# A hybrid decoder layer on eight cores: the first slot loaded tile by tile, parameters on another queue, TensorE run before the data

## The chip, the cores and the metric

One Trainium2 chip, all eight cores; each core computes 64 of the 512 rows of the output. The time is device time in microseconds of the slowest core. The engines are called TensorE (PE in the rows), VectorE (DVE), ScalarE (ACT), GpSimd (POOL) and SyncE (SP); a q behind a name is that engine's DMA queue.

## What is computed

One layer of a decoder, in f32, with 2048 channels:

```python
u = rms_norm(x, attn_norm)
gq, gk, gv, gg, ga, sq, sk, sv = split_cols(u @ w_in)      # 512,512,1024,1024,16,1024,128,128 columns
o_gla = gla_group(gq, gk, gv, gg, ga, ...)                 # gated linear attention, 4 heads, chunks of 64
o_swa = swa_sink_group(sq, sk, sv, sinks, positions)       # window of 128, 16 heads, rotary, sinks
h = x + concat([o_gla, o_swa]) @ w_out
h = h + conv_ffn(rms_norm(h, ffn_norm), ...)               # (silu(conv3(x@w_gate)) * (x@w_up)) @ w_down, 5632 wide
y = rms_norm(h, final_norm)
```

The weights are 2048 x 4368, 2048 x 2048 and three of 2048 x 5632 or its transpose. Each core reads all of them, about 200 MB.

## The kernel before

Each core works on its 64 rows and, for the keys, on a window of 512 rows that ends with them. There is no exchange between cores. The weights come as 1 MB slots: a slot holds four contraction tiles (QC = 4) of 128 rows by 512 columns, so that a partition receives 2 KB for each tile and 8 KB for a slot. A list, `LOADS`, names every load in order: x and weight slot 0, x and weight slot 1, x and weight slot 2, x and weight slot 3, then the weight slots. x has four slots of the same size, 128 channels by 512 rows for each tile. Each load goes to a place in a ring (`RING`), seven places at first and more as other buffers fall free. SyncE walks through the list, waits for the place to be free (`slots_used`, for a weight slot: TensorE has used it) and issues the DMA. `raw_loaded` has a semaphore for each ring place, and `LOAD_COUNT` says which count of it a load brings.

The numbers are multiplied in two parts. For a contraction tile of x, ScalarE writes a high part times the norm's gain (L712, `uT_hi`, a copy to the matmul's rounded type, with the gain from the parameters as its scale), and VectorE writes the rest, x times gain minus the high part (L981, `uT_lo`). For a weight piece, ScalarE writes the high part (L700, `whi`), and VectorE the rest in place of the raw weights (L973, `low_...`). TensorE then does three matmuls for each product: high with high (L1307), low with high (L1309) and high with low (L1308). In slot 0 a weight piece is one tile, in slots 1 to 3 it is two. The first four slots are the keys of the linear attention: each tile is twelve matmuls, four heads by three, 128 columns of weights against 512 rows of the window. So slot 0 is tiles 0 to 3, and slot 1 starts with tile 4.

After the four tiles of an x slot ScalarE squares the slot (L718), and GpSimd adds the four squares into `square_sums` (L579 to L583), for the norm's mean. ScalarE's squares of slot 1 and later wait for GpSimd's sums of the slot before.

In slot 0 the first tile is loaded ahead of the rest. SyncE issues, in this order: x tile 0 (L537, 256 KB), the parameters (L543, 107 KB), weight tile 0 (L537), the other three x tiles in one DMA (L541, 768 KB), the other three weight tiles (L541), then slot 1's x (L550) and weights (L545) and, behind them, three small constants. ScalarE and VectorE wait for `par_loaded` before the first tile. ScalarE's first activation has the table load ahead of it, behind the wait for x tile 0. GpSimd sets constants at the start: `set_ready` reaches 2 when `ones`, a tile of 128 x 128 ones, is set. TensorE's first instruction is the first matmul of tile 0. It uses PSUM banks 0 to 3 in slots 0 to 3; bank 7 is first written by the sums of squares, after tile 15.

After the keys come narrow slots (W_SM), the window's queries (W_SQ), the rest of the projections, the attention stages, W_out and the FFN's groups. All run in the order of TensorE's slots; stages that turn or mix something are placed between tiles by number (`between`). `swa_turn`, which turns the softmax's probabilities, is such a stage, and is the first place after the start where TensorE waits.

Of the kernel before, what the change touches and what calls it, by code (L numbers as in the profile page):

```python
# [25 lines left out]
P = 128  # L26
# [131 lines left out]
    RING.append(min((r for r, (frm, before) in HOLDS.items() if frm <= _w < before), key=lambda r: _filled.get(r, -1)))  # L158
    _filled[RING[-1]] = _d
LOAD_OF = {what: d for d, what in enumerate(LOADS)}  # L160
LOAD_COUNT = [sum(r == RING[d] for r in RING[:d + 1]) for d in range(len(LOADS))]
SLOT_BEFORE = [max((e for e in range(d) if RING[e] == RING[d]), default=None) for d in range(len(LOADS))]


# [25 lines left out]
def build(nc, xw, xt, xq_in, pos, wsm, ws, wa_in, wau_in, par_in, cst_in, sinks, final_norm, out):  # L190
# [161 lines left out]

    raw_loaded = {r: sem("raw_loaded_" + r) for r in HOLDS}
    hi_done, lo_done, w_used = sem("hi_done"), sem("lo_done"), sem("w_used")
    x_hi, x_lo, x_sq, sq_added = sem("x_hi"), sem("x_lo"), sem("x_sq"), sem("sq_added")
    uq_ready = sem("uq_ready")
    par_loaded, cst_loaded, pos_loaded, sink_loaded, wau_loaded = (
# [6 lines left out]
    wa_loaded, wa_hi, wa_lo, alow_ready = sem("wa_loaded"), sem("wa_hi"), sem("wa_lo"), sem("alow_ready")  # L364
    sv_turned, sv_ready = sem("sv_turned"), sem("sv_ready")
    keep_ready = sem("keep_ready")
    x_first, w_first = sem("x_first"), sem("w_first")
    sin_in, sin_out, trig_ready = sem("sin_in"), sem("sin_out"), sem("trig_ready")
    log_decay, tails_ready = sem("log_decay"), sem("tails_ready")
    z_done, z_abs, z_min, z_exp, z_ln, decay_ready, e_key, e_query, ke_ready = (  # L370
# [109 lines left out]
    @block.sync  # L480
    def _(sp):
        def wait_place(slot):

            if slot.startswith("early"):

                slots_used(sp, W_SQ)
            elif slot == "sums":

                sp.wait_ge(e_key, 1)
                sp.wait_ge(e_query, 2)  # L490
            elif slot == "decay":

                sp.wait_ge(qe_ready, 1)
            elif slot == "rope":

                sp.wait_ge(q_ready, 2)
            elif slot == "query":

                slots_used(sp, W_XT)
            elif slot == "scored":  # L500

                slots_used(sp, W_GV)
            elif slot in ("late0", "late1"):

                slots_used(sp, W_WIDE)
            elif slot == "keys":

                slots_used(sp, W_WIDE)
                sp.wait_ge(sc_done, 2)
            elif slot == "turned":  # L510

                slots_used(sp, W_FFN)
            elif slot == "gated":

                sp.wait_ge(go_ready, 2)
            elif slot == "mixed":

                sp.wait_ge(mix_turned, 4)

        firsts = []  # L520
        for d, (kind, n) in enumerate(LOADS):
            before = SLOT_BEFORE[d]
            if before is not None:

                was, m = LOADS[before]
                if was == "x":
                    sp.wait_ge(x_lo, QC * (m + 1))
                    sp.wait_ge(x_sq, m + 1)
                else:
                    slots_used(sp, m + 1)  # L530
            else:
                wait_place(RING[d])
            to = raw[RING[d]]
            if n == 0:

                src, first, tile = (xw[0], x_first, WT) if kind == "x" else (ws[0], w_first, NW)
                sp.dma_start(to[:, 0:tile], src[:, 0:tile]).then_inc(first, 16)  # L537
                firsts.append((to[:, tile:], src[:, tile:], raw_loaded[RING[d]]))
                if kind == "w":
                    for rest, frm, landed in firsts:  # L540
                        sp.dma_start(rest, frm).then_inc(landed, 16)  # L541
                elif d == 0:
                    sp.dma_start(par[:, :], par_in).then_inc(par_loaded, 16)  # L543
            elif d == 3:
                sp.dma_start(to[:, :], ws[1]).then_inc(raw_loaded[RING[d]], 16)  # L545
                sp.dma_start(cst[:, :], cst_in).then_inc(cst_loaded, 16)
                sp.dma_start(raw_a[:, :, :].rearrange("p k r -> p (k r)"), wa_in).then_inc(wa_loaded, 16)
                sp.dma_start(wau[:, :], wau_in).then_inc(wau_loaded, 16)
            elif kind == "x":
                sp.dma_start(to[:, :], xw[n]).then_inc(raw_loaded[RING[d]], 16)  # L550
            elif W_XT <= n < W_GV:
                sp.dma_start(to[:, :], xt[n - W_XT]).then_inc(raw_loaded[RING[d]], 16)
            elif W_SM <= n < W_SQ:
                sp.dma_start(to[:, 0:QC * SMALL], wsm[n - W_SM]).then_inc(raw_loaded[RING[d]], 16)
            else:
                sp.dma_start(to[:, :], ws[n - 4 * (n >= W_SM) - 4 * (n >= W_GV)]).then_inc(raw_loaded[RING[d]], 16)
        sp.wait_ge(y_dve, 2)
        sp.dma_start(out[:, 2 * NW:], xq[0:OWN, 2 * NW:]).then_inc(stored, 16)
        sp.wait_ge(stored, 16)
# [129 lines left out]
    def _(act):  # L689
        step = stepper(act, act_step)  # L690

        def split_hi(p):

            if p == 0:
                act.wait_ge(w_first, 16)
            else:
                wait_load(act, ("w", PIECES[p][0]))
            if FREE_AFTER[p]:
# [1 line left out]
            act.activation(piece(whi, p), piece(raw, p), ACT.Copy).then_inc(hi_done, 1)  # L700


        act.wait_ge(par_loaded, 16)
        for j in range(4):
            chunk = raw[RING[LOAD_OF["x", j]]]
            for c in range(QC):
                kt = QC * j + c
                if kt == 0:
                    act.wait_ge(x_first, 16)
                else:  # L710
                    wait_load(act, ("x", j))
                act.activation(uhi[:, kt, :], chunk[:, WT * c:WT * c + WT], ACT.Copy,  # L712
# [591 lines left out]
    def _(pe):  # L1304
# [240 lines left out]
        def between(s, w, c):  # L1545
# [39 lines left out]
            if w >= W_FFN + 4 and c == QC - 1:  # L1585
# [3 lines left out]
                if j == 0:  # L1589
                    if kind == "gate":  # L1590
                        turn_gate(b)
                    elif kind == "up":
                        turn_up(b)

        for w in range(NSLOT):
            slot(w)

# [77 lines left out]
```

## Time and profile before

| | us |
|---|---|
| three runs | 668.14, 667.21, 692.6; median 668.14 |
| profiled execution | 666.88 |
| its span on the slowest core, core 3 | 665.0 |
| spans of cores 0 to 7 | 663.4, 659.9, 664.8, 665.0, 660.6, 660.0, 662.3, 660.9 |
| TensorE busy | 600.3 (90%) |
| VectorE, ScalarE, GpSimd busy | 385.3, 344.1, 101.8 |
| moved by DMA | 201.96 MB, mean 304 GB/s |

A span runs from the first to the last instruction of a core. The profile shows the slowest core unless another is named. The times in the rows count from the start of that core's span. In a timeline, a row has the start, the duration, the engine, the line, the operation, what it writes and reads, how many were merged, and in brackets how long the engine was idle before it and what ended the wait. A matmul's duration runs to its last result, and matmuls overlap in the pipeline: what one costs in a series is the distance between starts.

### The profile page before, as it was taken

Reading aid. Unit: us, or ns where it says so; the run is one execution under the profiler, and the core shown is the slowest. Engines: PE = TensorE matmul, PEld = TensorE weight load, DVE = VectorE, ACT = ScalarE, POOL = GpSimd, SP = SyncE. Lnnn points to the kernel's source line nnn. Section 1 sums busy time; section 2 is a strip of 40 time slices with the busy share of each in tenths; the row PEclk is TensorE's granted clock in tenths of the full one; section 3 lists DMA queues with packets and bytes.
Section 4 is the critical chain, followed back from the end, with each engine's and each line's share of the span. In section 5 each row is a group of like instructions: output and inputs, shape, how many; then the busy total and the mean of one; then the engine's idle time right before and its main releaser. Section 6 shows DMA issues by size and latency. Waiting matters only on the chain.

```text
span 665.0 us, 6555 instructions; the slowest of 8 cores (659.9 to 665.0 us)
## 1 busy us (share of the span) xinstructions
PE 600.3 (90%) x2488; PEld 370.8 (56%) x2488; DVE 385.3 (58%) x449; ACT 344.1 (52%) x399; POOL 101.8 (15%) x78
## 2 busy tenths in 40 slices
PE   3999999999998989999998989898987898978954
PEld 2788733347997555354564646464542636454543
DVE  2896314044686776646556666555645648354784
ACT  3752052154687575546464646363635555263774
POOL 1672116710002000200101010101010100001032
PEclk9999999999997999999999999898998999978998
DMA  8955699589698999999999999999999999999951
GB/s 251 340 188 185 230 323 343 208 268 330 219 327 271 313 319 344 340 343 340 340 333 346 345 337 339 339 342 343 340 342 341 335 344 342 338 338 336 336 181 32
DMA packets 28864, 201.96 MB, mean 304 GB/s; under 512 B 3294, under 2 KB 3550, under 8 KB 4894
## 3 DMA queue, kind: packets, MB, share of 16 engines
q1 hardware_dynamic: 28496, 200.07, 89.0%
q0 software_dynamic: 256, 1.20, 0.7%
q8 instruction: 20, 0.33, 0.2%
q10 hardware_dynamic: 80, 0.26, 0.2%
q14 instruction: 12, 0.10, 0.1%
HBM read 201.00 MB, written 0.52 MB: 303 GB/s over the span
## 4 chain that ended last, share of the span: by engine, by line
PE 58%; DMA 12%; ACT 11%; DVE 9%; issue 8%; POOL 1%; SPq 0%; POOLq 0%; ACTq 0%; DVEq 0%
PE ps L1408 17%; DMA raw_keys<-ws 5%; PE ps L1426 5%; PE ps L1418 5%; PE ps L1307 5%; PE ps L1308 5%; PE ps L1309 5%; DMA raw_late<-ws 5%; PE ps L1356 4%; PE ps L1368 4%; ACT whi L700 4%; ACT whi_extra L700 3%; DVE low_own L973 3%; PE ps L1362 2%; DVE conv L1201 2%
## 5 line engine op out<-in xcount | busy, mean ns | idle before, releaser
L973 DVE TENSOR_TENSOR low_own<-raw_own,whi 128x1024 fp32r<-128x1024 f32 (+2 forms) x46 | 64.0, 1407 | 40.6 <-ACT whi L700 40.5
L653 POOL TENSOR_TENSOR silu<-silu,rstd_bcast 128x256 f32<-128x256 f32 x11 | 25.3, 2298 | 342.2 <-ACT silu L863 342.2
L700 ACT ACTIVATE whi<-raw_own 128x1024 fp32r<-128x1024 f32 (+2 forms) x46 | 53.2, 1167 | 37.8 <-PE ps L1309 23.1
L1408 PE MATMUL ps<-raw_own,query_rows 128*66 128x512 f32 x160 | 71.7, 596 | 0.0
L1426 PE MATMUL ps<-whi,hiddenT 128*128 128x512 f32 x88 | 41.5, 472 | 16.2 <-DVE hiddenT L1218 16.2
L973 DVE TENSOR_TENSOR low_own<-raw_own,whi_extra 128x2048 fp32r<-128x2048 f32 (+1 forms) x19 | 41.3, 2179 | 24.9 <-ACT whi_extra L700 24.9
L1408 PEld LDWEIGHTS ps<-raw_own,query_rows 128*66 128x66 f32 x160 | 22.1, 140 | 43.4 <-issue 43.1
L1307 PE MATMUL ps<-uT_hi,whi 128*128 128x512 f32 (+1 forms) x96 | 35.2, 367 | 10.6 <-DVE low_own L973 10.6
L1418 PE MATMUL ps<-whi,ub 128*128 128x512 f32 x88 | 35.8, 407 | 0.0
L1309 PE MATMUL ps<-uT_lo,whi 128*128 128x512 f32 (+1 forms) x96 | 34.9, 363 | 0.0
L700 ACT ACTIVATE whi_extra<-raw_own 128x2048 fp32r<-128x2048 f32 (+1 forms) x19 | 34.3, 1809 | 0.0
L1418 PE MATMUL ps<-low_own,ub 128*128 128x512 f32 x80 | 33.9, 424 | 0.0
L1418 PE MATMUL ps<-whi_last,ub 128*128 128x512 f32 x44 | 20.7, 470 | 14.1 <-DVE low_own L973 7.1
L1426 PEld LDWEIGHTS ps<-whi,hiddenT 128*128 128x128 f32 x88 | 18.8, 213 | 25.1 <-DVE low_own L973 18.6
L973 DVE TENSOR_TENSOR low_own<-raw_own,whi_last 128x2048 fp32r<-128x2048 f32 (+1 forms) x15 | 29.9, 2002 | 2.3 <-ACT whi_last L700 2.3
L848 ACT ACTIVATE up_rows<-ps 128x512 f32<-128x512 f32 x11 | 6.5, 595 | 45.2 <-PE ps L1418 45.2
L973 DVE TENSOR_TENSOR low_mixed<-raw_mixed,whi 128x2048 fp32r<-128x2048 f32 x6 | 13.8, 2292 | 27.7 <-ACT whi L700 27.7
L1308 PE MATMUL ps<-uT_hi,low_own 128*128 128x512 f32 (+1 forms) x80 | 28.7, 358 | 0.0
L1426 PE MATMUL ps<-low_own,hiddenT 128*128 128x512 f32 x72 | 28.3, 393 | 0.0
L973 DVE TENSOR_TENSOR low_decay<-raw_decay,whi 128x2048 fp32r<-128x2048 f32 (+1 forms) x7 | 13.9, 1986 | 23.6 <-ACT whi L700 23.5
L1307 PEld LDWEIGHTS ps<-uT_hi,whi 128*128 128x128 f32 x96 | 18.6, 193 | 15.4 <-DVE low_own L973 11.7
L981 DVE SCALAR_TENSOR_TENSOR uT_lo<-raw_own,params,uT_hi 128x512 fp32r<-128x512 f32 x16 | 19.1, 1222 | 13.2 <-ACT uT_hi L712 13.2
(357 smaller groups left out, 1452.9 us busy)
## 6 DMA issues: line engine op xcount, KB each, us to landing
raw_own<-ws SPq DMA_DIRECT2D x87, 1024.0 KB, 19.3
raw_late<-ws SPq DMA_DIRECT2D x18, 1024.0 KB, 31.2
raw_decay<-ws SPq DMA_DIRECT2D x11, 1024.0 KB, 24.9
raw_sums<-ws SPq DMA_DIRECT2D x10, 1024.0 KB, 23.2
raw_scored<-ws SPq DMA_DIRECT2D x10, 1024.0 KB, 27.4
raw_keys<-ws SPq DMA_DIRECT2D x9, 1024.0 KB, 28.5
raw_gated<-ws SPq DMA_DIRECT2D x9, 1024.0 KB, 29.8
raw_mixed<-ws SPq DMA_DIRECT2D x8, 1024.0 KB, 31.5
```

Of the source, the lines that this page charges most:

```text
L653: pool.tensor_tensor(sg[:, :, :], sg[:, :, :], rB2[:, 0:OWN].rearrange("p (o t) -> p o t", o=1) .broadcast_to([P, 4, OWN]), ALU.mult).then ...
L700: act.activation(piece(whi, p), piece(raw, p), ACT.Copy).then_inc(hi_done, 1)
L973: dve.tensor_tensor(piece(low, p), piece(raw, p), piece(whi, p).bitcast(F32), ALU.subtract).then_inc(lo_done, 1)
L981: dve.scalar_tensor_tensor(out=ulo[:, kt, :], in0=chunk[:, WT * c:WT * c + WT], scalar=par[:, R_ATTN + kt:R_ATTN + kt + 1], in1=uhi[:, kt, ...
L1307: pe.matmul(dst, a[0], b[0], start=first, stop=False, skip_group_check=True)
L1308: pe.matmul(dst, a[1], b[0], start=False, stop=False, skip_group_check=True)
L1309: return pe.matmul(dst, a[0], b[1], start=False, stop=last, skip_group_check=True)
L1356: ins = pe.matmul(ps[7 - g][0:Q, :], uf[:, kt, :], unsplit(w, c), start=kt == 0, stop=kt == KT - 1, skip_group_check=True)
L1368: ins = pe.matmul(ps[5 - g][0:Q, :], uf[:, kt, :], unsplit(w, c), start=kt == 0, stop=kt == KT - 1, skip_group_check=True)
L1408: ins = pe.matmul(ps[0][0:Q, :], uf[:, kt, :], unsplit(w, c), start=first, stop=last, skip_group_check=True)
L1418: ins = pe.matmul(ps[1][:, :], ub[:, kt, :], part, start=first and n == 0, stop=last and n == 1, skip_group_check=True)
L1426: ins = pe.matmul(ps[4 + j][:, :], hT[:, b % 2, c, :], part, start=b == 0 and c == 0 and n == 0, stop=b == FB - 1 and c == QC - 1 and n == ...
```

## The change

Slot 0 is loaded as eight DMAs of one tile each, x and weights in turn, each with a semaphore of its own. The parameters are issued by ScalarE. ScalarE does a small activation once the ones are set, in front of its wait for the parameters. TensorE does twelve matmuls of the ones by the ones into bank 7 before its first slot; their result is not used. As slot 0's two loads no longer count on `raw_loaded`, `LOAD_COUNT` leaves the first two loads out.

```diff
-LOAD_COUNT = [sum(r == RING[d] for r in RING[:d + 1]) for d in range(len(LOADS))]
+LOAD_COUNT = [sum(r == RING[d] for r in RING[2:d + 1]) for d in range(len(LOADS))]
...
+    table_in = sem("table_in")
...
-    x_first, w_first = sem("x_first"), sem("w_first")
+    x_tile, w_tile = [sem(f"x_tile{c}") for c in range(QC)], [sem(f"w_tile{c}") for c in range(QC)]
...
-        firsts = []
...
             if n == 0:
 
-                src, first, tile = (xw[0], x_first, WT) if kind == "x" else (ws[0], w_first, NW)
-                sp.dma_start(to[:, 0:tile], src[:, 0:tile]).then_inc(first, 16)
-                firsts.append((to[:, tile:], src[:, tile:], raw_loaded[RING[d]]))
                 if kind == "w":
-                    for rest, frm, landed in firsts:
-                        sp.dma_start(rest, frm).then_inc(landed, 16)
-                elif d == 0:
-                    sp.dma_start(par[:, :], par_in).then_inc(par_loaded, 16)
+                    first_x = raw[RING[LOAD_OF["x", 0]]]
+                    for c in range(QC):
+                        at = slice(NW * c, NW * c + NW)
+                        sp.dma_start(first_x[:, at], xw[0][:, at]).then_inc(x_tile[c], 16)
+                        sp.dma_start(to[:, at], ws[0][:, at]).then_inc(w_tile[c], 16)
...
-            if p == 0:
-                act.wait_ge(w_first, 16)
+            if PIECES[p][0] == 0:
+                act.wait_ge(w_tile[PIECES[p][1]], 16)
...
+        act.dma_start(par[:, :], par_in).then_inc(par_loaded, 16)
+
+        act.wait_ge(set_ready, 2)
+        act.activation(junk[:, 0:1], ones[0:Q, 0:1], ACT.Copy).then_inc(table_in, 1)
+        act.wait_ge(table_in, 1)
         act.wait_ge(par_loaded, 16)
         for j in range(4):
             chunk = raw[RING[LOAD_OF["x", j]]]
             for c in range(QC):
                 kt = QC * j + c
-                if kt == 0:
-                    act.wait_ge(x_first, 16)
+                if j == 0:
+                    act.wait_ge(x_tile[c], 16)
...
+        pe.wait_ge(set_ready, 2)
+        for _ in range(12):
+            pe.matmul(ps[7][:, 0:P], ones[:, :], ones[:, :], start=True, stop=True)
+
         for w in range(NSLOT):
             slot(w)
```

## Rows read from the trace of the kernel before

**Rows 1.** The page's busy times (part 1) and its DMA slices (part 2).
```profile
PE 600.3 (90%) x2488; PEld 370.8 (56%) x2488; DVE 385.3 (58%) x449; ACT 344.1 (52%) x399; POOL 101.8 (15%) x78
...
DMA  8955699589698999999999999999999999999951
```

**Rows 2.** Stretches: length, busy time by engine, clock, DMA share, GB/s; core 3.
```profile
4.00:9.00 5.00, 0.00 (x0) 0.00 (x0) 1.15 (x2) 2.64 (x3) 0.00 (x0) 1.00 0.98 300
...
40.00:60.00 20.00, 20.00 (x100) 16.75 (x99) 16.70 (x21) 5.70 (x8) 11.10 (x7) 1.00 0.43 154
424.00:640.00 216.00, 191.36 (x651) 110.41 (x650) 125.49 (x121) 112.01 (x99) 13.20 (x6) 0.94 0.99 336
```

**Rows 3.** Timeline of TensorE: two rows of core 7, one of core 3.
```profile
22.70 0.50 PE L1307 MATMUL ps<-uT_hi,whi 128*128 128x512 f32 x1 [0.23 <-DVE low_own L973]
...
202.05 1.16 PE L1320 MATMUL ps<-consts,prob 66*128 66x66 f32 x15 [2.73 <-ACT prob L773]
...
203.86 2.02 PE L1320 MATMUL ps<-consts,prob 66*128 66x66 f32 x16 [2.76 <-ACT prob L773]
```

**Rows 4.** Timeline of ScalarE in slot 0, core 3.
```profile
5.23 1.28 ACT L712 ACT_TABLE_LOAD   x1 [5.23 <-DMA raw_own<-xw]
...
7.93 0.63 ACT L700 ACTIVATE whi<-raw_own 128x512 fp32r<-128x512 f32 x1 [0.68 <-DMA raw_own<-ws]
...
14.41 0.63 ACT L700 ACTIVATE whi<-raw_own 128x512 fp32r<-128x512 f32 x1 [1.27 <-DMA raw_own<-ws]
```

**Rows 5.** Timeline of TensorE, core 3: tiles 0, 1, 3, 4; `spread_rstd`.
```profile
9.34 0.80 PE L1307 MATMUL ps<-uT_hi,whi 128*128 128x512 f32 x1 [9.34 <-DVE low_own L973]
...
14.20 0.63 PE L1309 MATMUL ps<-uT_lo,whi 128*128 128x512 f32 x1
...
15.83 0.50 PE L1307 MATMUL ps<-uT_hi,whi 128*128 128x512 f32 x1 [0.99 <-DVE low_own L973]
...
23.91 0.39 PE L1309 MATMUL ps<-uT_lo,whi 128*128 128x512 f32 x1
24.52 0.50 PE L1307 MATMUL ps<-uT_hi,whi 128*128 128x512 f32 x1 [0.22 <-DVE low_own L973]
...
63.28 1.05 PE L1444 MATMUL ps<-diag,ones 128*128 128x128 f32 x8
```

**Rows 6.** Timelines of ScalarE, VectorE and GpSimd ahead of and behind tile 4.
```profile
17.23 1.91 ACT L718 ACTIVATE x_squares<-raw_own 128x2048 f32<-128x2048 f32 x1
...
20.95 1.07 ACT L700 ACTIVATE whi<-raw_own 128x1024 fp32r<-128x1024 f32 x1 [0.59 <-DMA raw_own<-ws]
...
22.15 2.31 DVE L973 TENSOR_TENSOR low_own<-raw_own,whi 128x1024 fp32r<-128x1024 f32 x1
...
26.75 1.21 DVE L973 TENSOR_TENSOR low_own<-raw_own,whi 128x1024 fp32r<-128x1024 f32 x1
...
23.46 2.15 POOL L583 TENSOR_TENSOR square_sums<-square_sums,x_squares 128x512 f32<-128x512 f32 x1
```

**Rows 7.** SP's issues, with landings: parameters (L543), x slots 1 to 3 (L550).
```profile
1.20 0.42 SPq L543 DMA_DIRECT2D params<-par  x1
3.07 1.33 SPq L550 DMA_DIRECT2D raw_own<-xw  x1
...
params<-par SPq DMA_DIRECT2D x1, 107.0 KB, 4.2
...
DMA to landing us min/median/max: 14.6/17.7/22.0
```

**Rows 8.** Timeline of TensorE behind two waits, cores 6 and 4.
```profile
511.42 0.76 PE L1426 MATMUL ps<-whi,hiddenT 128*128 128x512 f32 x1 [2.83 <-DVE hiddenT L1218]
...
514.12 0.56 PE L1426 MATMUL ps<-whi,hiddenT 128*128 128x512 f32 x1
...
582.90 0.47 PE L1426 MATMUL ps<-whi,hiddenT 128*128 128x512 f32 x1 [2.19 <-DVE hiddenT L1218]
583.20 0.40 PE L1426 MATMUL ps<-low_mixed,hiddenT 128*128 128x512 f32 x1
```

**Rows 9.** Core 7's span and clock.
```profile
core 7: 660.9 us, clock 0.967
```

## The prediction

> **What bounds the kernel now.** I read the page's head first: TensorE is busy 600 of 665.0 us, and the DMA slices stand at 9 nearly everywhere [rows 1]. So two resources can set the end, and I asked of each stretch which one does. In the stretches view the DMA engines are full from 4 us on, with 300 GB/s in the next five microseconds; from 40 to 60 us they are busy for 0.43 only, since slots wait for TensorE; from 424 to 640 us they are at 0.99 and 336 GB/s [rows 2]. The start is thus bound by arrivals, the middle by TensorE, the FFN by transfers.
>
> Would a microsecond won at the start reach the end? On core 7 the matmul of contraction tile 4 starts at 22.70 and the turn of the probabilities at 202.05; on core 3, 24.52 [rows 5] and 203.86 [rows 3]. The difference is 179.35 and 179.34 us, on cores whose starts lie 1.8 us apart. So whatever shifts tile 4's start shifts everything up to 204 us by the same amount. Slots come free with TensorE there, so the transfers move along too; from then on the bytes left are fixed and the engines are full, so the shift should stay to the end. The question becomes: **when does tile 4 start?**
>
> The first 25 us, engine by engine. ScalarE loads its table at 5.23, after the first x tile has landed; the weight tile lands at 7.93, and the last three weight tiles at 14.41 [rows 4]. TensorE's twelve matmuls of tile 0 start from 9.34 to 14.20, one each 0.44 us (512 columns: the 1.2 GHz level); it waits 0.99 us for tile 1, then starts 36 from 15.83 to 23.91, one each 0.23 us (the 2.4 GHz level), and waits 0.22 us for tile 4 [rows 5]. The clock column says 1.00 even for such stretches, so I take the level from the pitch.
>
> What releases tile 4 is not the first slot's data. ScalarE's squares of slot 0 run until 19.1, slot 1's weights land at 20.95 with ScalarE idle before them, the high part takes 1.07, and VectorE's low part takes 2.31 from 22.15 to 24.46, while GpSimd adds squares; the next such low part, with GpSimd idle, takes 1.21 [rows 6].
>
> **The change, part by part.**
>
> *Table and parameters.* The table load of 1.28 us [rows 4] moves ahead of the data. It takes 1.28 off the path to the first matmul, but the first weight tile lands at 7.93, 0.68 after ScalarE is idle, so only the larger of the two waits goes. Parameters leave SP's queue: one issue of 0.42 us [rows 7] less ahead of the first weight tile. Their issue is new on ScalarE; the nearest row is SP's 0.42, done long before 5 us, cost 0 because ScalarE has nothing to do until data come. If they land late, ScalarE and VectorE both wait. Before they took 4.2 us from issue [rows 7], so about 5.0, still ahead of x. The tiny activation and its wait: some 0.2 us, hidden the same way. First matmul: weight tile at about 7.5, plus 0.63 and 0.7 (from 7.93 the way to 9.34 took 1.41 [rows 4, 5]), gives 8.9 instead of 9.34.
>
> *Tile by tile.* Eight transfers of 256 KB replace four. The bytes of slot 0 are the same, so the last pair still lands near 14.4, and the pairs between at 9.8 and 12.1. With 1.4 us behind each landing, tiles 1, 2, 3 are ready at 11.2, 13.5, 15.8, not 15.8, 17.0, 18.3. One tile is 12 matmuls: 2.73 us at 0.227. At the upper level throughout TensorE does tile 0 from 8.9, runs on, and has done tile 3 at 19.8. That is 4.7 us earlier than today's 24.5, and it gains nothing by itself, as tile 4 is late next.
>
> *SP's queue.* Slot 1's x is issued at 3.07 today [rows 7]. Eight issues stand ahead of it instead of five, each 0.42 and a few hundredths between, so it goes out near 4.5 and its weights near 5.9 (today 4.45). Slot 1's x lands 14.6 us after its issue [rows 7], at 17.7; the engines have been full since 4 us [rows 2], so the issue is hidden behind bytes already queued. Cost of the later issue: 0, and 1.4 if that cover were absent. What smaller rows cost isn't separable in a row: the nearest are 300 GB/s from 4 to 9 us, where many rows are short, and 336 in the FFN, where nearly all are of 8 KB [rows 2]. 1.57 MB more in short rows take 5.2 us at the one and 4.7 at the other: bounds 0 and 0.5 us later for slot 1. I take 0.2, nearer to none, since today's first slot is short rows in part already.
>
> The Trainium skill, DMA: Bandwidth & Descriptors, section Bandwidth, speaks against the split: it wants transfers of at least 1 MiB for 75% of peak. By that rule the first slot would come far slower than today. The measured stretch, where the first transfers are of 768 KB or less and the engines still move 300 GB/s [rows 2], doesn't agree with it for queued transfers.
>
> *Squares move up.* With the last pair at 14.4 ScalarE does the squares of slot 0 from 15.1 to 17.0 instead of 17.2 to 19.1. Slot 1's x is there at 17.7, its two high parts end at 19.0, VectorE's before 21. The weights land at 21.15, high part until 22.2. GpSimd's four additions start 2.2 us earlier, and would end at 23.4 instead of 25.6 [rows 6]. So the low part takes between 1.21 and 2.31; I take 1.5: tile 4 at 23.7 instead of 24.52. **Gain 0.8 us**, with ends at 1.2 (uncontended, weights on time) and -0.4 (contended, 0.5 late). Behind it, the next low part ends at 27.96, 2.0 us before TensorE needs it: the slack bears 0.8.
>
> *TensorE kept running.* Twelve f32 matmuls, two records each. Eight such records took 1.05 us [rows 5], so 24 take 3.2 us at the upper level and 6.3 at the lower. They start near 1.2, when the ones are set, and end between 4.4 and 7.5, before any data. Cost 0: TensorE has no other work. Worth: at most 11 matmuls x 0.21 = 2.3 us of tile 0, all of it in front of the wait for tile 4. So 0 too.
>
> Sum: 666.88 us (profiled execution; span 665.0 and 1.9 around it) - 0.8 = 666.1. The median shown is 668.14, 1.3 above the profiled execution, and the lowest 667.21. I put the forecast for a median between: **666.7 us**.
>
> **The rivals.**
>
> *A. The lower clock comes back at tile 4 (slower than before).* The wait of 0.22 us at 24.5 becomes one of 1.5 to 3.9 us, because tiles 1 to 3 finish early. What follows such waits: after 2.83 us idle on core 6 the matmuls run at the lower level from 511.42 to 514.12, seven of them; after 2.19 us on core 4 the pitch is 0.23 at once [rows 8]. Reading every TensorE wait of the eight cores in this way, all 29 between 2.3 and 5.5 us (2.83 is one, core 3's 2.76 at 203.86 another [rows 3]) are followed by the lower level, at once or a few matmuls on, 23 between 0.95 and 1.5 us by none, and those near 2.2 by either. Seven matmuls cost 7 x 0.2 = 1.4 us and stand on the path, since TensorE has no idle time behind tile 4 until 201. Result: 666.7 + 1.4 = 668.1; with eleven, 668.9. It decides where the wait is as long as those 29. For it: at the upper level from tile 0 on, the wait is 23.7 - 19.8 = 3.9. Against it: the warm-up may end 2 to 4 us before the data, so that tile 0 runs low again by the same rows (up to 2.3 us lost); tile 3 then ends near 22.0 and the wait is 1.7. The part that keeps TensorE warm would be what makes this loss.
>
> *B. Slot 1 lands later.* SP's issues or the short rows delay it by 1.4 + 0.5 us at worst: landing at 22.85, tile 4 at 22.85 + 1.07 + 1.21 + 0.1 = 25.2, or at 26.3 with a contended low part. That is 0.7 to 1.8 us later than now, against 667.5 for no shift in the same terms: 668.2 to 669.3. Against it: full engines from 4 us on.
>
> *C. All of it arrives.* If slot 1 came 1.5 us earlier since no large transfer stands between the pairs, tile 4 would be at 22.2, slack then stops it at 2.0: 665.5. Nothing in the rows moves its bytes forward, so it is unlikely.
>
> *D. The front doesn't matter.* If the full transfers of the FFN [rows 2] absorb the shift, the time stays at 666.7 + 0.8 = 667.5. For it: core 7 is 1.8 us ahead of core 3 at tile 4 and its span is 4.1 us shorter [rows 9], so the late stages scatter more than the front does. Against it: bytes are fixed and the engines never rest.
>
> **How the numbers follow.** Forecast 0.38, A 0.27, B 0.08, C 0.07, D 0.20. The centres run from 665.5 to 669.3; the shown undisturbed runs spread over 1.3 us, which goes on both sides: range 664.4 to 669.6. A change of 2% is 13.3 us, about what can be told from no change here; no case comes near it. Faster by over 2%: 0.01, within 0.98, slower 0.01.
>
> **What would show it.** Right: first matmul near 8.9, ScalarE's table load before 3 us, slot 1's weights within 0.7 us of 20.95, tile 4 between 23.3 and 24.2, and the turn of the probabilities 179.3 us behind it. A shows as a pitch of 0.43 in the matmuls after tile 4's start and a difference of over 180 to the turn. B shows in the landing of slot 1's weights. The forecast is wrong if tile 4 starts before 22.5, or if the shift at 204 us isn't found at the end.

## The result: slower by 0.6%

The changed kernel takes 670.96 us (median of 20 executions), the kernel before 667.05 us beside it. The ratio is **1.006, with a 95% interval of 1.0046 to 1.0074**. The forecast was 666.7 us, the range 664.4 to 669.6: wrong in size and, since the interval excludes 1, in direction. The profiled execution of after took 670.28 us against 666.88.

Two runs of the same changed kernel on other chips gave 1.0101 [1.0056, 1.0146] and 1.0034 [1.0013, 1.0056]. So the sign holds; the size may depend on the chip. Some executions of either kernel take some per cent longer, with cores at a lower granted clock; the ratios leave them out.

The page of the changed kernel, first line, busy times of TensorE and the DMA slices:

```profile
span 668.5 us, 6608 instructions; the slowest of 8 cores (658.6 to 668.5 us)
...
PE 606.4 (91%) x2512; PEld 375.4 (56%) x2512; DVE 382.1 (57%) x449; ACT 343.7 (51%) x400; POOL 99.7 (15%) x78
...
DMA  7983589869689899999999999999999999999961
GB/s 146 315 271 129 189 274 331 339 185 328 245 278 343 273 329 334 343 348 348 342 336 329 346 344 348 341 325 344 345 349 342 325 335 347 345 342 338 344 242 31
```

TensorE is 6.1 us busier than in [rows 1], 5.1 of them in its 24 new records, and the first slice (16.7 us) moves 146 GB/s. Reading one core hides what happened. Span and clock of all cores:

```profile
core 0: 662.2 us, clock 0.964
core 1: 667.8 us, clock 0.964
core 2: 668.4 us, clock 0.959
core 3: 658.6 us, clock 0.971
core 4: 668.5 us, clock 0.961
core 5: 662.6 us, clock 0.969
core 6: 658.6 us, clock 0.968
core 7: 660.8 us, clock 0.966
```

In the pairs of neighbours 0/1, 2/3 and 4/5 one core is 5.6 to 9.8 us behind the other. The timelines show the split at once (us; "weights of slot 1" is the start of their high part, which waits for the landing; "turn" that of the probabilities):

| core | first matmul | weights of slot 1 | turn | turn before |
|---|---|---|---|---|
| 0 | 9.94 | 18.44 | 201.74 | 203.66 |
| 1 | 10.81 | 27.21 | 210.21 | 202.26 |
| 2 | 10.42 | 27.48 | 211.07 | 204.93 |
| 3 | 8.20 | 18.38 | 200.82 | 203.86 |
| 4 | 11.94 | 28.02 | 212.45 | 204.49 |
| 5 | 10.31 | 19.47 | 202.09 | 203.57 |
| 6 | 7.93 | 19.37 | 201.43 | 204.41 |
| 7 | 10.40 | 21.13 | 203.74 | 202.05 |

Before, slot 1's weights landed at 19.46 to 22.59 us on the eight cores. Now cores 0, 3, 5 and 6 are 0.9 to 2.7 us earlier than they were, core 7 is 1.7 later, and cores 1, 2 and 4 are 4.6 to 5.4 us later than the latest of before. The slowest core sets the time.

Stretches 2 to 8, 8 to 14 and 424 to 640 us (columns as in [rows 2]), core 4 and then its neighbour, core 5:

```profile
2.00:8.00 6.00, 4.17 (x22) 3.98 (x21) 0.00 (x0) 0.67 (x2) 1.09 (x2) 1.00 0.78 103
8.00:14.00 6.00, 2.06 (x5) 1.67 (x6) 2.01 (x3) 1.86 (x3) 0.00 (x0) 0.58 0.93 146
...
424.00:640.00 216.00, 193.56 (x670) 112.28 (x669) 128.12 (x129) 112.53 (x99) 13.16 (x6) 0.96 1.00 341
...
2.00:8.00 6.00, 4.58 (x22) 4.28 (x21) 0.00 (x0) 0.79 (x3) 1.09 (x2) 1.00 0.92 190
8.00:14.00 6.00, 3.69 (x9) 2.95 (x10) 4.76 (x7) 5.17 (x9) 0.00 (x0) 0.72 1.02 365
...
424.00:640.00 216.00, 189.53 (x654) 109.89 (x652) 127.34 (x123) 110.48 (x100) 16.06 (x7) 0.96 0.98 334
```

Read the last two columns together. From 8 to 14 us core 4's DMA engines are 0.93 busy, and yet they move 146 GB/s; core 5's move 365. **Busy engines are not full rate.** Before, the even cores had such a stretch too (121 to 134 GB/s from 2 to 8 us), but from 8 to 14 us they moved 292 to 317. In the FFN the late core moves 341 GB/s and the early one 334: 7 x 216 us is 1.5 MB, or 4.4 us at that rate. But in the stretch ahead of it, 212 to 424 us, it moved 334 and its neighbour 337, so the gain over both is 0.9 MB, 2.6 us. Between cores 4 and 5, 10.36 us at the turn become 5.9 us in the spans; between cores 2 and 3, with 342 and 335 GB/s in the FFN, 10.25 us become only 9.8.

ScalarE of core 4, the slowest:

```profile
0.75 0.41 ACTq L702 DMA_DIRECT2D params<-par  x1
1.19 1.28 ACT L705 ACT_TABLE_LOAD   x1 [1.19 <-PEq L1662]
...
9.69 0.72 ACT L716 ACTIVATE uT_hi<-raw_own,params 128x512 fp32r<-128x512 f32 x1 [7.01 <-DMA params<-par]
...
28.02 1.06 ACT L699 ACTIVATE whi<-raw_own 128x1024 fp32r<-128x1024 f32 x1 [2.37 <-DMA raw_own<-ws]
```

TensorE of core 4:

```profile
1.08 5.08 PE L1602 MATMUL ps<-ones 128*128 128x128 f32 x24 [1.08 <-POOL ones L565]
...
11.94 0.79 PE L1311 MATMUL ps<-uT_hi,whi 128*128 128x512 f32 x1 [5.78 <-DVE low_own L977]
...
30.39 0.80 PE L1311 MATMUL ps<-uT_hi,whi 128*128 128x512 f32 x1 [4.68 <-DVE low_own L977]
...
36.10 0.49 PE L1312 MATMUL ps<-uT_hi,low_own 128*128 128x512 f32 x1
36.43 0.39 PE L1313 MATMUL ps<-uT_lo,whi 128*128 128x512 f32 x1
...
212.45 1.22 PE L1324 MATMUL ps<-consts,prob 66*128 66x66 f32 x16 [2.73 <-ACT prob L777]
```

The table load is early, as meant, but the parameters release the first high part only at 9.69. TensorE's keep-busy matmuls end at 6.16, and it then waits 5.78 us. Tile 4 starts at 30.39 after a wait of 4.68, and its first 13 matmuls take 5.71 us, 0.44 apart: the 1.2 GHz level. At the 0.23 of [rows 5] they would take 2.99. From tile 4 to the turn it is 182.06 us, 2.7 more than the 179.35 of [rows 3].

### The profile page after: what moved, and what is told of

It is laid out like the page before. It is cut to its first block, busy times and chain, and to the rows that moved or that the text cites. A ratio compares the mean times of both kernels' runs of the same rounds, so it can differ in the third digit from the quotient of the medians.

```text
span 668.5 us, 6608 instructions; the slowest of 8 cores (658.6 to 668.5 us)
## 1 busy us (share of the span) xinstructions
PE 606.4 (91%) x2512; PEld 375.4 (56%) x2512; DVE 382.1 (57%) x449; ACT 343.7 (51%) x400; POOL 99.7 (15%) x78
## 4 chain that ended last, share of the span: by engine, by line
PE 58%; DMA 12%; ACT 10%; DVE 9%; issue 8%; SPq 2%; POOL 1%; POOLq 0%; ACTq 0%; DVEq 0%
PE ps L1412 17%; DMA raw_late<-ws 5%; PE ps L1422 5%; PE ps L1311 5%; PE ps L1312 5%; PE ps L1313 5%; DMA raw_scored<-ws 5%; PE ps L1360 4%; PE ps L1372 4%; PE ps L1430 4%; ACT whi L699 4%; ACT whi_extra L699 3%; DMA raw_own<-ws 2%; DVE low_own L977 2%; PE ps L1366 2%
## 5 line engine op out<-in xcount | busy, mean ns | idle before, releaser
L977 DVE TENSOR_TENSOR low_own<-raw_own,whi 128x1024 fp32r<-128x1024 f32 (+2 forms) x46 | 62.4, 1374 | 42.9 <-ACT whi L699 42.8
L985 DVE SCALAR_TENSOR_TENSOR uT_lo<-raw_own,params,uT_hi 128x512 fp32r<-128x512 f32 x16 | 17.6, 1131 | 18.7 <-ACT uT_hi L716 18.7
L699 ACT ACTIVATE whi_last<-raw_own 128x2048 fp32r<-128x2048 f32 (+1 forms) x15 | 24.9, 1672 | 1.7 <-PE ps L1313 0.9
```

Source lines behind the costliest of these rows:

```text
L977: dve.tensor_tensor(piece(low, p), piece(raw, p), piece(whi, p).bitcast(F32), ALU.subtract).then_inc(lo_done, 1)
L985: dve.scalar_tensor_tensor(out=ulo[:, kt, :], in0=chunk[:, WT * c:WT * c + WT], scalar=par[:, R_ATTN + kt:R_ATTN + kt + 1], in1=uhi[:, kt, ...
```

## Experiments

Ratios are to the kernel before on the same chip, with 95% intervals, from five rounds each. The landing of slot 1's weights and the rates are from each kernel's one profiled execution. The diffs show the lines that carry an edit, not all of it.

### One part at a time

**e1_no_tiles**: the changed kernel with slot 0's four loads as before.

```diff
-                    for c in range(QC):
-                        sp.dma_start(first_x[:, at], xw[0][:, at]).then_inc(x_tile[c], 16)
-                        sp.dma_start(to[:, at], ws[0][:, at]).then_inc(w_tile[c], 16)
+                sp.dma_start(to[:, 0:tile], src[:, 0:tile]).then_inc(first, 16)
+                ...
+                        sp.dma_start(rest, frm).then_inc(landed, 16)
```

> The changed kernel with slot 0 loaded as before (first tiles, then the rest in two DMAs of 768 KB); parameters on ScalarE's queue, early table and TensorE's twelve matmuls stay. Theory S (the split into eight short DMAs makes the start slower on some cores): ratio 1.000 +- 0.002 to the kernel before, slot 1's weights on the worst core by 23 us. Theory P (the parameters land late on the other queue, 9.7 us on the worst core): ratio 1.004 to 1.006, and landings of 8 to 10 us again. Theory W (TensorE's matmuls): also 1.004 or more.

**1.0007 [0.9984, 1.0030]**. Slot 1's weights at 18.84 to 22.66 us, latest turn 205.91.

**e2_tiles_only**: the kernel before with the eight tile loads, parameters second on SP, no early table, no keep-busy matmuls.

```diff
+                        sp.dma_start(first_x[:, at], xw[0][:, at]).then_inc(x_tile[c], 16)
+                        sp.dma_start(to[:, at], ws[0][:, at]).then_inc(w_tile[c], 16)
```

> The kernel before with nothing changed but slot 0 as eight DMAs of 256 KB, x and weights in turn; parameters second on SP's queue as before, no early table, no matmuls ahead. Theory S: ratio 1.005 to 1.007, a worst core whose slot 1 weights land at 26 to 28 us and which moves under 200 GB/s until 14 us. Theory P or W: ratio 1.000 +- 0.002 or a gain, tile 4 no later than before.

**0.9987 [0.9959, 1.0015]**. The profile has the pattern: slot 1's weights at 26.88, 25.88 and 24.95 us on cores 0, 4 and 6, at 18.83, 19.91 and 20.36 on their neighbours, latest turn 210.56. But the time did not rise. The pattern is not chance: over the executions timed the spans of neighbours differ by 5.1 us in the mean, against 2.5 in the kernel before beside it (standard errors 0.5 and 0.2). But the later core of a pair ends at 663.3 us in the mean, no later than before (663.8), and the earlier one at 658.1 instead of 661.4.

**e3_par_only**: the kernel before with the parameters on ScalarE's queue.

```diff
-                    sp.dma_start(par[:, :], par_in).then_inc(par_loaded, 16)
...
+        act.dma_start(par[:, :], par_in).then_inc(par_loaded, 16)
```

> The kernel before with nothing changed but the parameters, issued by ScalarE instead of SP. Theory S: ratio 1.000 +- 0.002, though the parameters may land at 7 to 9 us on a core whose start is slow. Theory P: ratio 1.004 or more, first matmul of the slow cores at 12 us instead of 10.7.

**1.0022 [0.9995, 1.0049]**. First high parts of x at 6.71 to 9.25 us, first matmul at 10.29 in the mean against 9.57 before; slot 1's weights not late (latest 21.79).

**e4_warm_only**: the kernel before with the twelve keep-busy matmuls.

```diff
+        for _ in range(12):
+            pe.matmul(ps[7][:, 0:P], ones[:, :], ones[:, :], start=True, stop=True)
```

> The kernel before with nothing changed but TensorE's twelve matmuls of ones ahead of slot 0. All landings as before. Theories S and P: ratio 1.000 +- 0.002, tile 4's start unchanged against slot 1's landing; tile 0 partly at either level of the clock. Theory W: ratio 1.004 or more.

**1.0018 [0.9991, 1.0044]**, latest turn 205.84. It waits 2.2 to 5.8 us before the first data in spite of them. No single part has a loss that its interval tells from none. The changed kernel itself was not run on this chip, so what it would have lost here isn't known.

### Combinations, and contiguous tiles

These four shared a chip whose cores were granted a clock of only 0.88 to 0.93 over the whole program, so they are read against each other rather than against the runs on other chips.

**a0_changed**: the changed kernel, not edited.

> The changed kernel as it is, beside the next three on one chip. Ratio 1.006 as measured, one core of most pairs with slot 1's weights at 25 to 28 us and its partner at 18 to 21, turn of the probabilities of the worst core at 210 us or later.

**1.0101 [1.0056, 1.0146]**; slot 1's weights at 25.98 to 27.44 us on cores 1, 3, 4 and 6, at 17.99 to 19.64 on the other four.

**f1_par_on_sp**: the parameters go back to SP, second in its queue.

```diff
-        act.dma_start(par[:, :], par_in).then_inc(par_loaded, 16)
+                        if c == 0:
+                            sp.dma_start(par[:, :], par_in).then_inc(par_loaded, 16)
```

> The changed kernel with only the parameters back on SP's queue, second as before. Theory S (the eight short DMAs alone make one core of a pair late): ratio 1.005 to 1.007 like the changed kernel. Theory SP (it takes both, the split and a second queue with very short rows): ratio 1.000 +- 0.002, the worst slot 1 landing a microsecond or two earlier than in the changed kernel.

**1.0057 [1.0012, 1.0102]**, slot 1's weights up to 25.86. So the loss doesn't need the parameters on the second queue.

**f2_tiles_par**: no early table load, no keep-busy matmuls.

```diff
-        act.activation(junk[:, 0:1], ones[0:Q, 0:1], ACT.Copy).then_inc(table_in, 1)
-        act.wait_ge(table_in, 1)
-            pe.matmul(ps[7][:, 0:P], ones[:, :], ones[:, :], start=True, stop=True)
```

> The changed kernel without the early table load and without TensorE's twelve matmuls: tile by tile and parameters on ScalarE's queue alone. Theory SP: ratio 1.006, the whole loss. Theory W (TensorE's matmuls or the table take part): ratio 1.000 to 1.002.

**1.0037 [0.9997, 1.0078]**, slot 1's weights up to 27.74, first matmul at 11.23 in the mean. Nor do the late slots need the table load or the keep-busy matmuls.

**f3_contiguous**: all four parts stay, but slot 0's x and weights are handed in tile by tile, each tile one block of 256 KB in inputs of its own.

```diff
-                        sp.dma_start(first_x[:, at], xw[0][:, at]).then_inc(x_tile[c], 16)
+                        sp.dma_start(first_x[:, at], x0[c]).then_inc(x_tile[c], 16)
```

> The changed kernel with slot 0's x and weights handed in tile by tile, so that each of the eight DMAs reads one contiguous 256 KB instead of 128 rows of 2 KB that lie 8 KB apart; the rows written stay 2 KB. Theory R (the scattered reads make the slow start): ratio 1.002 or less, the worst slot 1 landing below 23 us. Theory L (the length of the rows written, or the number of DMAs, makes it): ratio 1.006 and landings of 25 to 28 us again.

**0.9941 [0.9904, 0.9978]**: from a loss to a gain, with the number of transfers, their order and their bytes untouched. Slot 1's weights at 21.16 at the latest. So neither the eight issues nor the order costs the time, but how slot 0's source is read.

### Which property of the source

**g4_contiguous** is f3 again on another chip; **g3_contig_no_warm** leaves out its keep-busy matmuls; **g1_contig_only** has the contiguous tiles as its only change from before.

```diff
-            pe.matmul(ps[7][:, 0:P], ones[:, :], ones[:, :], start=True, stop=True)
```

> The kernel of f3_contiguous once more, as the reference for the next three on their chip. Ratio 0.994 +- 0.003; slot 1's weights on the worst core at 21 us.

**0.9982 [0.9966, 0.9997]**.

> The contiguous kernel without TensorE's twelve matmuls. Theory W0 (they are hidden by the wait for slot 1): same ratio as g4_contiguous to 0.002. If they cost through a lower clock at tile 4, this one is 1 to 2 us faster, with tile 4's wait shorter than 2 us; if they help, 1 us slower.

**0.9973 [0.9956, 0.9990]**: faster than the kernel before, and the keep-busy matmuls add nothing to it that the intervals show.

> The kernel before with slot 0 as eight contiguous DMAs, x and weights in turn, and nothing else of the change: parameters second on SP's queue, no early table, no matmuls. If the gain is that of the reads, ratio as g4_contiguous to 0.002; if parameters and table carry part of it, 0.002 to 0.003 above.

**1.0006 [0.9988, 1.0024]**; first matmul at 10.12 in the mean against 7.30 in g3, slot 1's weights by 21.86. The first weight tile comes late (in use at 10.48 us on core 1), so moving the parameters and the table load may help here. That isn't shown: the intervals of g1 and g3 touch, and on the cores that start late or stall (1, 2, 5 and 7) the positions, of which more below, took 30 to 46% of the engines' time from 2 to 8 us.

**g2_stride_10k**: the tiles' rows stay 2 KB, but the rows of slot 0 are handed in 10 KB apart instead of 8 KB, also in inputs of their own.

```diff
+    w0 = _np.ascontiguousarray(_np.pad(ws[0], ((0, 0), (0, NW))))
-                        sp.dma_start(to[:, at], ws[0][:, at]).then_inc(w_tile[c], 16)
+                        sp.dma_start(to[:, at], w0[:, at]).then_inc(w_tile[c], 16)
```

> The changed kernel, with slot 0's x and weights handed in with rows of 10 KB, of which the last 2 KB are not read: each of the eight DMAs reads 128 rows of 2 KB that lie 10 KB apart instead of 8 KB. Theory A (it is the distance of 8 KB, at which all of a DMA's rows fall on the same part of the memory): ratio below 1.002, worst slot 1 landing below 23 us, as with contiguous tiles. Theory G (any gap between the rows costs): ratio 1.006 or more, landings of 25 to 28 us as in the changed kernel.

**1.0002 [0.9979, 1.0025]**, slot 1's weights by 23.24. That spoke for the 8 KB distance as the cause, but the changed kernel hadn't run on that chip.

**h1_changed** (not edited) and **h2_stride_10k** (g2 again), side by side on one chip:

> The changed kernel itself, beside the two kernels below on one chip. Theory A (the 2 KB rows of slot 0's tiles lie 8 KB apart in HBM, and reads of that form keep one core of a pair of neighbours at 100 to 200 GB/s): 1.004 to 1.010 times the kernel before, with slot 1's weights landing at 25 to 28 us on one core of two or three pairs. Theory N (the distance of the rows is not it; the late core is a matter of the chip or of the order of the transfers): 1.000 to 1.010, and the same landing as in the kernel with the rows 10 KB apart, within 2 us.

> The changed kernel with slot 0's x and weights handed in with rows of 10 KB instead of 8 KB, the last 2 KB unused: the same transfers, rows of 2 KB, bytes and order, only the distance from row to row differs. Theory A: 0.998 to 1.002, slot 1's weights before 23.5 us on every core, latest start of the turn of the probabilities below 206 us. Theory N: as the changed kernel on this chip, within 0.2%.

**h1 1.0034 [1.0013, 1.0056], h2 0.9970 [0.9953, 0.9987].** Slot 1's weights at 26.64, 26.86, 27.94 and 27.21 us on one core of every pair in h1, at 21.92 at the latest in h2. Over the executions timed, the spans of neighbours differ by 7.2 us in h1, 4.0 in h2 and 3.2 in the kernel before (means, standard errors 0.4, 0.4 and 0.2).

**h3_before_10k**: the kernel before, with the same 10 KB inputs.

```diff
-                src, first, tile = (xw[0], x_first, WT) if kind == "x" else (ws[0], w_first, NW)
+                src, first, tile = (x0, x_first, WT) if kind == "x" else (w0, w_first, NW)
```

> The kernel before with slot 0's source rows 10 KB apart, nothing else. Its even cores move only 121 to 134 GB/s from 2 to 8 us. Theory A: that slow stretch is the same effect, so no core stays under 150 GB/s from 4 to 10 us, the first x tile lands by 5 us on every core, the matmuls start by 9.5 us everywhere; 0.996 to 1.000. Theory N: even cores as in the kernel before, first matmuls up to 10.7 us, 1.000.

**1.0001 [0.9982, 1.0020]**. The first x tile is in use by 5.22 us everywhere, as theory A wanted; but all cores move only 44 to 100 GB/s from 4 to 6 us, cores 1, 2, 5 and 7 still 70 to 142 from 6 to 8, and the matmuls start up to 11.99. So a second cause was at work.

### Place and positions

On the chip of these three the kernel before took 686 us, with granted clocks of 0.88 to 0.93, and there is no ratio. Only the landings and rates of their first 25 us are read; a0, on a chip with a clock about as low, has slot 1's weights as late as after has.

**i1_copies_8k**: the inputs of their own with rows 8 KB apart, as in the original.

```diff
+    w0 = _np.array(ws[0])
-                        sp.dma_start(to[:, at], ws[0][:, at]).then_inc(w_tile[c], 16)
+                        sp.dma_start(to[:, at], w0[:, at]).then_inc(w_tile[c], 16)
```

> The changed kernel with slot 0's x and weights handed in as inputs of their own (x0, w0), their rows still 8 KB apart. The kernel with the 10 KB distance also read from inputs of its own, so this run separates the distance from the place. Theory A (distance of 8 KB between 2 KB rows): as the changed kernel, 1.003 to 1.010, slot 1's weights at 25 to 28 us on one core of two or more pairs. Theory P (where the bytes lie in memory): as the kernel with the 10 KB distance, 0.997 to 1.001, slot 1's weights before 23.5 us on every core.

Slot 1's weights at 23.60 us on core 1 and by 22.04 on the others. Theory A wanted 25 to 28 and missed; theory P (the place) wanted under 23.5 on every core and missed by 0.1 us on one. **The row distance alone doesn't make slot 1 late.** It may still have a part, as the queues' shares below show.

**i2_10k_pos_late** and **i3_pos_late**: GpSimd issues the positions (1 KB, read for each of 128 partitions) and the sinks only after slot 0's last weight tile; i2 with the 10 KB inputs, i3 with the original ones.

```diff
+        pool.wait_ge(w_tile[QC - 1], 16)
         pool.dma_start(posb[:, :], pos.partition_broadcast(P).rearrange("p o s -> p (o s)")).then_inc(pos_loaded, 16)
```

> The changed kernel with the 10 KB distance, and GpSimd issues its two early DMAs (the positions, the same 1 KB row read for all 128 partitions, and the sinks) only after slot 0's last weight tile has landed. In the kernel with the 10 KB distance alone the late cores still drop to 85 to 97 GB/s from 6 to 10 us. Theory R (that dip comes of the reads of one same row): no core below 150 GB/s from 6 to 10 us, slot 1's weights by 21 us on every core, 0.994 to 0.997. Theory S (the dip is something else): rates as with the 10 KB distance alone, 0.997 to 0.999.

> The changed kernel itself (8 KB distance) with the positions and the sinks issued only after slot 0's last weight tile has landed. Theory A: nothing changes for the tiles; slot 1's weights at 25 to 28 us on one core of two or more pairs, 1.003 to 1.008. Theory R (the reads of one same row by 128 partitions hold up the tiles): slot 1's weights before 23.5 us everywhere, 0.997 to 1.001.

In i2 every core moves 239 to 258 GB/s from 2 to 8 us and 291 to 320 from 8 to 14, none is under 254 from 6 to 10, and slot 1's weights are there by 21.08. In i3 they are there by 23.00. Theory R's landings hold in i3, and in i2 but for 0.08 us; its ratios weren't measured.

The two causes can be separated in the queues' shares. From 2 to 8 us: core 5 of h1, core 5 of i3, cores 1 and 3 of i1, core 4 of i2, core 1 of h3 (packets, MB, share of the 16 engines' time; q1 is SP's queue, q0 GpSimd's, nearly all positions):

```profile
q1 hardware_dynamic: 271, 0.51, 65.8%
...
q0 software_dynamic: 1, 0.00, 1.1%
```

```profile
q1 hardware_dynamic: 285, 0.53, 60.4%
```

```profile
q1 hardware_dynamic: 464, 0.85, 47.8%
q0 software_dynamic: 35, 0.12, 42.4%
```

```profile
q1 hardware_dynamic: 414, 0.77, 79.2%
...
q0 software_dynamic: 11, 0.04, 1.5%
```

```profile
q1 hardware_dynamic: 723, 1.33, 91.7%
```

```profile
q0 software_dynamic: 38, 0.13, 47.5%
q1 hardware_dynamic: 392, 0.67, 42.7%
```

- *What slot 0 is read from.* i2 and i3 differ in this alone, and neither has positions in flight here. Read in place (i3), 0.53 MB took 60% of six microseconds on core 5, 146 GB/s while they had the engines; one core of each pair is like that (138 to 182) and its neighbour is not (282 to 298). From inputs of their own with rows 10 KB apart (i2) all eight cores have 242 to 287, and the slowest, core 4, moves 1.33 MB. So the source is a cause.
- *Place or distance.* The copies with rows 8 KB apart (i1) leave this open. By bytes they are like the 10 KB inputs: 0.76 to 1.20 MB on SP's queue against 0.78 to 1.11 in h2, where h1, in place, has 0.47 to 0.58 on its four late cores. That speaks for the place. But while they had the engines, core 1 of i1 had 296 GB/s, and cores 3 and 7, where the positions took only 1.5 and 2.0%, had 162 and 187: no better than the slow cores of i3, and below every core with 10 KB. That speaks for the distance.
- *The positions.* In h3 their 38 packets took 0.475 x 96 / 38 = 1.2 us of an engine each; those of SP's queue, 0.427 x 96 / 392 = 0.10 us (96 us is six microseconds of 16 engines).

From 8 to 14 us, core 5 of h1, then of i3:

```profile
q1 hardware_dynamic: 381, 0.69, 59.0%
q0 software_dynamic: 78, 0.13, 33.6%
```

```profile
q1 hardware_dynamic: 882, 1.90, 98.6%
```

With the positions in flight SP's queue moves 0.69 MB; with them elsewhere 1.90 MB. It is so on every core: in h1 the four late ones move 124 to 153 GB/s in this stretch, in i3 all eight 282 to 340, though four of them were as slow as in h1 until 8 us (106 to 142 against 96 to 116). The two ran on different chips. This is the stretch that made slot 1 late, and the one that the change made worse: the kernel before has slow cores from 2 to 8 us too, but moves 292 to 317 here. And where they go, the dip goes with them: i2, core 5, by the microsecond, as they land near 21 us:

```profile
16.00:17.00 1.00, 1.00 (x6) 0.81 (x6) 1.00 (x1) 0.18 (x1) 0.92 (x2) 1.00 0.94 283
17.00:18.00 1.00, 1.00 (x6) 0.84 (x5) 1.00 (x2) 0.00 (x0) 1.00 (x1) 1.00 1.53 138
18.00:19.00 1.00, 0.71 (x4) 0.25 (x2) 0.88 (x1) 0.00 (x0) 0.92 (x2) 1.00 1.08 58
19.00:20.00 1.00, 0.00 (x0) 0.00 (x0) 0.00 (x0) 0.00 (x0) 1.00 (x1) 1.00 0.29 30
20.00:21.00 1.00, 0.00 (x0) 0.00 (x0) 0.00 (x0) 0.14 (x1) 0.00 (x0) 1.00 0.80 282
```

The rate falls to 30 GB/s and is back at 282 in the microsecond in which they land. So i2 moves the dip and doesn't remove it: TensorE's wait at tile 4 was 4.52 us on that core.

## Why the prediction was wrong

**The path.** Right. The start is bound by arrivals, tile 4 is released by slot 1's weights, and what shifts tile 4 shifts the turn. On cores 3, 6 and 7 tile 4 starts at 21.52, 22.09 and 24.43 us and the turn is 179.30 to 179.34 behind it. The forecast had tile 4 at 23.7, and the upper end of the gain at 1.2 us. On cores 3 and 6 slot 1 came 2.6 and 2.0 us early, as rival C had it, and on core 3 the turn came 3.0 us earlier, more than C's slack of 2.0 allowed; the late core of three pairs paid more than that.

**The step that failed: the price of the split loads.** I bounded it by 0 and 0.5 us with two rates of one core [rows 2], and the later issues by 0, as the engines were busy from 4 us on. The bound was of bytes, and the price was in the rate of one core of a pair: slot 1's weights at 27.21, 27.48 and 28.02 us, 4.6 to 5.4 us behind the latest core of before. Both rows were of core 3, the early core of its pair; the even cores' 121 to 134 GB/s were in the same trace, and the forecast made no use of them. "Full engines" was the wrong cover: 0.93 busy was 146 GB/s. Nor is the price one of eight transfers as such: with the same eight, slot 1's weights are there by 21.92 us from the 10 KB inputs (h2) and by 23.00 with the positions read later (i3).

The Trainium skill, HBM Reference, section Specifications (TRN2), says that the two cores of a pair share their memory's bandwidth and that each gets about 358 GB/s with both streaming. The FFN's 341 and 334 GB/s agree with it; the 365 and 146 of cores 5 and 4 from 8 to 14 us, no equal shares, do not.

**The parameters' step failed too.** "About 5.0, still ahead of x" was SP's 4.2 us of [rows 7] carried over. On ScalarE's queue they took 4.9 us to land on core 6 and 8.9 on core 4, and held the first high part until 9.69. It cost little by itself (e3: 1.0022, not told from 1), and in the changed kernel slot 1 was later still.

**SP's queue.** "Eight issues, each 0.42" missed as well. Three DMA issues of core 4:

```profile
3.55 2.43 SPq L542 DMA_DIRECT2D raw_own<-ws  x1
...
9.74 2.55 SPq L549 DMA_DIRECT2D raw_own<-xw  x1
12.34 0.74 SPq L544 DMA_DIRECT2D raw_own<-ws  x1
```

Slot 1's x went out at 9.74 and its weights at 12.34, not at 4.5 and 5.9. In i2, where the engines kept pace, core 5's went out at 4.51 and 5.28. So eight issues alone don't hold the queue; the blocked issue goes with the slow reads.

**Rival B** (slot 1 lands later) was the right mechanism at less than half of its size: at most 1.9 us, where 4.6 to 5.4 were found, and with a chance of 0.08. **Rival A** (lower clock at tile 4) came on top on those cores: waits of 4.85, 5.47 and 4.68 us on cores 1, 2 and 4, and turns 180.6 to 182.1 us behind tile 4 instead of 179.35. Its cause here was the late slot, not the warm start: tile 0 ran at the lower level on all of them, and e2, without the keep-busy matmuls, has the same on cores 0 and 4 (waits of 4.31 and 4.13, turns 180.93 and 180.90 behind). The condition that rival A took from 29 of 29 waits doesn't hold in every run: in g3 core 7 went on at the lower level after a wait of 3.04 us at tile 4, core 4 after one of 3.08 at 0.23 us a matmul, its turn 179.30 behind.

**The keep-busy matmuls** were costed at 0 and worth 0, and no run shows otherwise: g3 and g4 differ by 0.0009, inside both intervals. The 24 records took 5.08 us, between the 3.2 and 6.3 predicted.

**"The shift should stay to the end"** held on some cores and not on others. Against the kernel before, the turn of cores 1 and 4 is 7.95 and 7.96 us later, and both spans end 7.9 later; core 2's 6.1 became 3.6. Over the executions timed, neighbours end 7.3 us apart in the mean (standard error 0.4), where the turns of the profiled one are 7.9 apart. That the time rose by 0.6% and not by the 1.1% of the latest turn's shift (212.45 against 204.93) is for the most part a matter of the slowest core: before it was core 3 with 665.0, and cores 1 and 4, at 659.9 and 660.6, had 4.4 to 5.1 us to lose first.

**The range** was added up too narrow: 1.3 us on both sides of 665.5 to 669.3 is 664.2 to 670.6. The measured 670.96 lies outside that too.

**The Trainium skill, DMA: Bandwidth & Descriptors, section Bandwidth**, spoke against the split by its wish for transfers of at least 1 MiB. The runs don't bear out size as the reason for the loss: f3 and h2 split into the same 256 KB and are faster than before (0.9941 and 0.9970), and i2 moves 239 to 258 GB/s from 2 us on in such transfers.

**What stays open.** Why slot 0's original inputs are read slowly on one core of a pair, and whether the place or the 8 KB distance makes it; the 10 KB inputs have the first x high part at 4.2 to 5.5 us (h2), the copies at 8 KB at 5.3 to 6.9 (i1), on different chips. How much of the time each of the two causes is worth: i1 to i3 have no ratio. Why the split alone (e2, 0.9987) lost nothing where the split with a second part did (f1, 1.0057) or may have (f2, 1.0037, its interval just reaching 1): they ran on different chips.

## What to carry to other kernels

Before a change at the start of a program is costed, read the rates of every core there, not of one: a DMA share near 1 with a low rate (0.93 at 146 GB/s here) doesn't mean that bytes move, and the cover that such engines seem to give is none. Ask of each small DMA in flight what engine time it takes, not how many bytes: a row read for 128 partitions took 41% of the engines' time beside 54% for the megabyte that SP's queue moved (i2, core 5, 15 to 21 us). When an experiment swaps a source for a copy in another form, run the plain copy too; here it took away half of an explanation that the ratios had seemed to prove. And read it on every core: one core of i1 alone would have given the opposite answer to another.

## Hardware behaviour that I had not expected

- **Neighbouring cores split at the start.** With both cores of a pair reading, one moved 365 GB/s and the other 146 (cores 5 and 4, 8 to 14 us). Which of the two is late isn't fixed: core 4 in after, core 5 in h1.
- **A broadcast read is dear on one core and cheap on its neighbour.** The same 80 packets of positions and sinks from 15 to 21 us, in i2, core 5 and then core 4:

```profile
q0 software_dynamic: 80, 0.14, 40.8%
...
q0 software_dynamic: 80, 0.14, 5.9%
```

  That is 0.49 against 0.07 us of an engine for each packet.
- **An issue on SP's queue can hold it for 2.4 to 3.8 us** (2.55 on core 4 of after, 3.82 on core 0 of h1) while the reads are slow, against 0.43 where they are not.
- **What the rows are read from matters**: the same bytes in rows of 2 KB were read at 138 to 182 GB/s of engine-busy time on one core of each pair from the original inputs, and at 242 to 287 on all eight from inputs of their own with rows 10 KB apart (i3 and i2, 2 to 8 us).
